# A layer kernel on 8 cores: instruction streams merged at build time by estimated times, elementwise work moved from GpSimd

## The edit

`Mix` now takes one instruction at a time. Each operation carries an estimated duration, each engine an estimated time at which it is free; a generator's instructions are queued, and the merger puts next the side instruction that could start by the time TensorE comes free, else the main stream's. Weights are requested from lists when a slot comes free (`u_fill`, `d_fill`), the first pass takes its gate and up weights in pairs with two more slots, the passes are five of 5, 5, 5, 5 and 2, and the last one runs tile by tile. The norms of the FFNs are side streams. The first x loads stand ahead of the branch, and the later ones wait for weights. In attention and projection all elementwise work leaves GpSimd for VectorE, and some copies and a scale leave VectorE for ScalarE; a free PSUM bank is chosen by the estimated time of its last use. The weights w_in come in nine pieces. The diff, cut to its core:

```diff
-PASSES = [(0, 5), (5, 10), (10, 14), (14, 18), (18, 22)]
+PASSES = [(0, 5), (5, 10), (10, 15), (15, 20), (20, 22)]
...
+    def ready(self, item):
+        return max((d.fin for d in self.want(item).values()), default=0.0)
+
+    def start(self, item):
+        return max(self.free[item[0]], self.ready(item))
...
+        t = max([self.free[eng]] + [d.fin for d in deps.values()])
+        if dma:
+            self.free[eng] = t + (0.55 if eng == "pool" else 0.06)
+            t = self.free[eng]
+            if t > self.dma_free:
+                self.dma_free = min(t, max(self.dma_free, self.free["pe"]))
+            self.dma_free += size / 230e3
+            op.fin = max(t + size / 230e3, self.dma_free) + 2.0
+        else:
+            if table is not None and table != self.table:
+                self.table = table
+                t += 1.28
+            self.free[eng] = t + cost
+            op.fin = t + cost + self.LAT[eng]
...
+            one, two = [S.ops[engname][:S.head[engname]] for S in scheds]
+            assert len(one) == len(two)
+            for a, b in zip(one, two):
+                assert a.val == b.val and not a.deps and not b.deps
+                issue(eng, a)
...
+    def fill(self, s):
+        S = self.S
+        while True:
+            while s.q and callable(s.q[0]):
+                s.q.popleft()()
+            if s.q or s.done:
+                return
+            S.cur = s.q
+            try:
+                r = next(s.gen)
+            except StopIteration:
+                s.done = True
+                r = 0.0
+            S.cur = None
+            if r is None and not s.q:
+                return
 
...
+            now = S.free["pe"]
+            cand = []
+            stuck = True
+            mt = None
+            if m is not None and m.q:
+                mt = S.start(m.q[0])
+                stuck = m.q[0][0] == "pe" and mt > now + 0.1
+            for s in sides:
+                if s.q:
+                    it = s.q[0]
+                    t = S.start(it)
+                    if it[4] and it[0] == "pool":
+                        t = max(t, S.dma_free - 3.0, now - self.AHEAD + 0.5 * (S.free["pool"] > now))
+                    cand.append((t, it[0], s))
+            pick = None
+            ok = [c for c in cand if c[0] <= now + (0.05 if c[1] == "pe" else self.AHEAD)
+                  and (c[2].w is None or stuck or c[2].v <= m.v)]
+            if ok:
+                pick = min(ok, key=lambda c: c[0])[2]
+            elif mt is not None and (not stuck or all(c[0] >= mt for c in cand)):
+                pick = m
+            elif cand:
+                pick = min(cand, key=lambda c: c[0])[2]
+            else:
+                idle += 1
+                assert idle < 3, "all streams blocked"
+                continue
+            idle = 0
+            it = pick.q.popleft()
+            S.put(it)
+            if it[0] == "pe" and pick.w is not None:
+                pick.v += it[6] / pick.w
...
+                i = min(range(len(self.free)), key=lambda j: self.when(self.free[j]))
...
+        c = cols(out) * (4.0 if out is None or lhsT.dtype == F32 else 1.0) * 0.000419
+        S.add("pe", lambda e: e.matmul(out, lhsT=lhsT, rhs=rhs, start=start, stop=stop), reads, writes, cost=c)
...
+        table = {AF.Silu: "silu", AF.Sin: "silu", AF.Ln: "ln", AF.Exp: "ln"}.get(func)
+        S.add("act", lambda e: e.activation(out=out, in_=in_, func=func, **kw), reads, writes, cost=0.17 + cols(out) * 0.00085, table=table)
...
+        c = 0.15 + cols(out) * (0.00205 if eng == "pool" else 0.00106)
+        S.add(eng, lambda e: e.tensor_tensor(out=out, in0=in0, in1=in1, op=op), reads, writes, cost=c)
...
+    def bank_free(b):
+        return max([d.fin for d in BPS[b].readers.values()] + [d.fin for d in BPS[b].writers.values()], default=0.0)
...
-    def load_x(t, parts=1):
+    def load_x(t, parts=1, after=()):
         s = slot_of[t]
         n = 8 // parts
         for i in range(parts):
             dma("sp", H[s][:, i * n:(i + 1) * n, :], dr["x"][t][:, i * n * 512:(i + 1) * n * 512].rearrange("p (c t) -> p c t", c=n),
-                [], BH[s][i * n:(i + 1) * n], ("H", s, i))
-        flag.add(("x", t))
+                list(after), BH[s][i * n:(i + 1) * n], ("H", s, i))
+        setf(("x", t))
 
     cnt = {"wgu": 0, "wd": 0, "sg": 0, "pt": 0, "wo": 0}
...
+    def norms_g(tag, tiles, gcol, prev=None, idx=None):
+        for i in (idx or range(len(tiles))):
+            if prev is not None:
+                yield from wait_for(("gu", prev, i))
+            yield from xn_norm(tag, tiles, i, gcol)
+
+    u_pend, u_free, u_slot = collections.deque(), [0, 1], {}
+    d_pend, d_free, d_slot = collections.deque(), [0, 1, 2], {}
+    WGX = {}
+
+    def u_fill():
+        while u_free and u_pend:
+            tag, which, f = u_pend.popleft()
+            sl = u_free.pop(0)
+            wf, wb = WGU[sl] if sl < 2 else WGX[sl]
+            u_slot[tag, f] = sl, wf.rearrange("p (g c n) -> p g c n", g=2, c=8), wb
+            dma("pool", wf, dr["wgu"][which][f], [], [wb], ("wgu", sl))
+            setf(("wgu", tag, f))
+
+    def d_fill():
+        while d_free and d_pend:
+            tag, which, j, m = d_pend.popleft()
+            sl = d_free.pop(0)
+            d_slot[tag, j, m] = sl
+            dma("pool", WD[sl][0], dr["wd"][which][j, m], [], [WD[sl][1]], ("wd", sl))
...
+        def release(f):
+            sl = u_slot[tag, f][0]
+            if sl < 2:
+                u_free.append(sl)
+            u_fill()
+
...
+            group = 2 if head and j == 0 else 1
+            for fa in range(f0, f1, group):
+                fs = range(fa, min(fa + group, f1))
+                for i in range(nt):
+                    if j == 0:
+                        yield from wait_for(("xn", tag, i))
+                    for f in fs:
+                        yield from unit(f, i, f0)
+                for f in fs:
+                    release(f)
...
+                d_free.append(sl)
+                if j < len(PASSES) - 2 or m < 5:
+                    d_fill()
+        if then is not None:
+            allow(*then)
+        f0, f1 = PASSES[-1]
+        dma("pool", WL[0], dr["wdl"][which], [], [WL[1]], "wl")
+        for i in range(nt):
             for f in range(f0, f1):
...
-            cp(WQK[:, c, :], ps[:, b, :], [BPS[b]], [BWQK])
+            cp(WQK[:, c, :], ps[:, b, :], [BPS[b]], [BWQK], eng="act")
...
-        dma("pool", W_INf, dr["w_in"], [], [BWIN], "w_in")
-        flag.add("w_in")
+        for i in range(9):
...
-        bkv = yield from proj(256)
...
-        tt(KR[:, tk], t1[0], t2[0], ALU.add, [t1[1], t2[1]], [BKR[t]], eng="pool")
+        tt(KR[:, tk], t1[0], t2[0], ALU.add, [t1[1], t2[1]], [BKR[t]], eng="dve")
+        bkv = yield from proj(256)
...
-            ts(dy[:, g, :], ps[:, b2, :], SC[:, C_PSC + g:C_PSC + g + 1], None, ALU.mult, None, [BPS[b2], BSC], [bdy[g]])
+            act(dy[:, g, :], ps[:, b2, :], AF.Copy, [BPS[b2], BSC], [bdy[g]], scale=SC[:, C_PSC + g:C_PSC + g + 1])
...
-                tt(dst[:, lo:528], cur[:, lo:528], cur[:, lo - step:528 - step], ALU.add, [curb], [dstb], eng="pool")
+                tt(dst[:, lo:528], cur[:, lo:528], cur[:, lo - step:528 - step], ALU.add, [curb], [dstb])
...
-                role = "dve" if kb % 7 in (0, 2, 4, 6) else "pool"
-                av, ab = ACC[role], BACC[role]
-                if first[role]:
-                    assert n0 == 0 or t == 0
-                    if n0:
-                        memset(av, 0.0, [ab], eng=role)
-                        tt(av[:, :, n0:512], av[:, :, n0:512], PT[pi][:, :, n0:512], ALU.add, [ab, BPT[pi]], [ab], eng=role)
-                    else:
-                        cp(av, PT[pi], [BPT[pi]], [ab], eng=role)
-                    first[role] = False
+                if kb == 0:
+                    cp(ACC, PT[pi], [BPT[pi]], [BACC])
                 else:
-                    tt(av[:, :, n0:512], av[:, :, n0:512], PT[pi][:, :, n0:512], ALU.add, [ab, BPT[pi]], [ab], eng=role)
+                    tt(ACC[:, :, n0:512], ACC[:, :, n0:512], PT[pi][:, :, n0:512], ALU.add, [BACC, BPT[pi]], [BACC])
...
-            cp(OU, ps[:, 4:6, :], [BPS[4], BPS[5]], [BOU])
-            tt(ACC["dve"], ACC["dve"], ACC["pool"], ALU.add, [BACC["dve"], BACC["pool"]], [BACC["dve"]])
+            cp(OU, ps[:, 4:6, :], [BPS[4], BPS[5]], [BOU], eng="act")
...
+    load_x(0, 4)
+    load_x(1, 2)
+    S.head = {e: len(S.ops[e]) for e in S.ENGS}
...
+    def xs():
+        for k, t in enumerate(first[2:]):
+            yield from wait_for(("wgu", "f1", k))
+            load_x(t, 2, [(WGU[k] if k < 2 else WGU[0])[1]])
+            yield 1.0
+        if late:
+            yield from wait_for(("pass", "f1", 0))
+            load_x(4, 2)
...
+    allow("f1", 0)
+    u_free += [2, 3]
+    WGX.update({2 + i: tile(("wgx", i), P0 + i * 4 * K, 4 * K, BF16) for i in range(2)})
+    mix.side(norms_g("f1", first, C_FFN1))
```

(214 more changed lines are left out.)

161 lines of the change are left out of this document (94 added, 67 removed).

## What the kernel has to compute

```python
h = x                                             # (4, 4096, 1024) f32
h = h + 0.5 * swiglu(rmsnorm(h, ffn1_norm), ffn1_w_gate, ffn1_w_up, ffn1_w_down)   # 1024 -> 2816 -> 1024
z = rmsnorm(h, mix_norm) @ w_in                   # 960 columns
c_q, c_kv, k_rope, z_pool = split(z)              # 256, 128, 64, 512
a = causal latent attention, 4 heads of 128 + 64 rotary, from c_q, c_kv, k_rope
p = trailing means over 2, 4, 8, 16 tokens minus the token, a 128x128 product and a scale for each of 4 groups
h = h + concat(a, p) @ w_out
h = h + 4-head cross attention of rmsnorm(h) into 256 memory tokens
h = h + 0.5 * swiglu(rmsnorm(h, ffn2_norm), ffn2_w_gate, ffn2_w_up, ffn2_w_down)
out = rmsnorm(h, final_norm)
```

## Where the time went without the edit

| | us |
|---|---|
| median of 3 runs | 2181.57 |
| lowest, highest | 2179.07, 2184.45 |
| the profiled execution, time | 2178.5 |
| the profiled execution, span of the slowest core (core 1) | 2176.9 |
| spans of the even cores | 2124.4 to 2128.3 |
| spans of the odd cores | 2168.1 to 2176.9 |
| busy on core 1: TensorE, VectorE, ScalarE, GpSimd | 1910.7, 991.4, 577.5, 341.0 |
| share of TensorE in the chain that ended last | 72% |

### Profiler output for the unedited kernel

How to read it: one execution, slowest core, us unless ns; L and a number is a source line. 1 busy time by engine, 2 the same in 40 slices (tenths; PEclk the granted TensorE clock), 3 DMA queues, 4 the chain that set the end, 5 groups by cost and what they waited for, 6 DMA issues and landing times.

```text
span 2176.9 us, 24288 instructions; the slowest of 8 cores (2124.4 to 2176.9 us)
## 1 busy us (share of the span) xinstructions
PE 1910.7 (88%) x8362; PEld 790.6 (36%) x8362; DVE 991.4 (46%) x1320; ACT 577.5 (27%) x866; POOL 341.0 (16%) x352
## 2 busy tenths in 40 slices
PE   3889998699886899999998686886987998999996
PEld 0234443244331344444443222232323443444442
DVE  2324245645453242424526366566774343433346
ACT  3311101020335201010012453543553442011103
POOL 1000000000000000001000356335650000010010
PEclk9899998899986999999999797898998998999998
DMA  8245333522222222212220000011112012232342
GB/s 215 58 75 95 58 62 87 118 61 42 48 78 68 38 35 39 45 27 47 44 49 1 20 1 10 11 30 29 35 34 68 1 20 39 45 47 46 56 70 117
DMA packets 52223, 112.58 MB, mean 52 GB/s; under 512 B 13440, under 2 KB 29312, under 8 KB 48768
## 3 DMA queue, kind: packets, MB, share of 16 engines
q0 software_dynamic: 30528, 65.78, 18.2%
q1 hardware_dynamic: 21568, 45.16, 6.3%
HBM read 163.05 MB, written 13.63 MB: 81 GB/s over the span
## 4 chain that ended last, share of the span: by engine, by line
PE 72%; DVE 10%; issue 6%; ACT 6%; DMA 3%; POOL 2%; DVEq 0%; ACTq 0%; SPq 0%; POOLq 0%
PE ps L286 72%; DVE arena L292 5%; ACT arena L289 4%; DVE arena L301 4%; POOL arena L292 2%; DMA arena<-pos 2%; DMA arena<-wgu 1%; ACT L289 1%; DVE arena L307 1%; ACT arena L305 0%; DMA arena<-wd 0%; DMA arena<-wo_s 0%; DVE arena L296 0%; DVE arena L298 0%; DVEq L147 0%
## 5 line engine op out<-in xcount | busy, mean ns | idle before, releaser
L286 PE MATMUL ps<-arena 128*128 128x512 bf16 (+2 forms) x8362 | 1910.7, 388 | 255.0 <-ACT arena L289 76.5
L286 PEld LDWEIGHTS ps<-arena 128*128 128x128 bf16 (+1 forms) x8362 | 790.6, 99 | 1374.6 <-issue 570.7
L289 ACT ACTIVATE arena<-ps 128x512 bf16<-128x512 f32 (+5 forms) x500 | 357.8, 725 | 1206.0 <-PE ps L286 1122.6
L292 DVE TENSOR_TENSOR arena<-ps,arena 128x512 bf16<-128x512 f32 (+1 forms) x342 | 233.4, 690 | 745.5 <-PE ps L286 700.8
L301 DVE SCALAR_TENSOR_TENSOR arena<-ps,arena 128x512 f32<-128x512 f32 (+1 forms) x445 | 305.6, 691 | 141.7 <-PE ps L286 134.1
L292 POOL TENSOR_TENSOR arena<-arena 128x1024 f32<-128x1024 f32 (+8 forms) x110 | 214.5, 1954 | 391.1 <-DVE arena L292 303.4
L301 DVE SCALAR_TENSOR_TENSOR arena<-arena 128x512 bf16<-128x512 f32 (+2 forms) x245 | 190.3, 827 | 149.9 <-ACT arena L289 99.8
L292 DVE TENSOR_TENSOR arena<-arena 128x1024 f32<-128x1024 f32 (+5 forms) x148 | 202.2, 1384 | 66.6 <-ACT arena L289 59.2
L289 ACT ACTIVATE arena<-arena 128x512 bf16<-128x512 f32 (+2 forms) x294 | 167.2, 622 | 205.5 <-DVE arena L301 119.0
L313 POOL DMA_DIRECT2D arena<-wgu x66 | 35.3, 537 | 733.7 <-PE ps L286 723.1
L313 POOL DMA_DIRECT2D arena<-wd x120 | 63.6, 538 | 454.1 <-PE ps L286 451.2
(11 more groups left out here) (17 smaller groups left out, 14.6 us busy)
## 6 DMA issues: line engine op xcount, KB each, us to landing
arena<-wgu POOLq DMA_DIRECT2D x66, 512.0 KB, 5.3
arena<-x SPq DMA_DIRECT2D x14, 1024.0 KB, 18.8
arena<-wd POOLq DMA_DIRECT2D x72, 128.0 KB, 5.3
arena<-wd POOLq DMA_DIRECT2D x48, 160.0 KB, 3.3
arena<-wo_s SPq DMA_DIRECT2D x24, 256.0 KB, 2.6
outT<-arena SPq DMA_DIRECT2D x6, 1024.0 KB, 3.9
arena<-w_mkv POOLq DMA_DIRECT2D x8, 512.0 KB, 6.0
tab_s<-arena SPq DMA_DIRECT2D x16, 256.0 KB, 2.3
```

The source lines that it names most:

```text
L286: S.add("pe", lambda e: e.matmul(out, lhsT=lhsT, rhs=rhs, start=start, stop=stop), reads, writes)
L289: S.add("act", lambda e: e.activation(out=out, in_=in_, func=func, **kw), reads, writes)
L292: S.add(eng, lambda e: e.tensor_tensor(out=out, in0=in0, in1=in1, op=op), reads, writes)
```

## Measured

Run time went down by 6.7%.

The changed kernel takes 2036.0 us against 2181.6 us, medians of runs side by side; the ratio is 0.933, with a 95% interval of 0.931 to 0.935. Even cores went from 2124 to 2128 us down to 2002 to 2007 us, odd ones from 2168 to 2177 us down to 2024 to 2032 us.

A forecast was written before the change was run, and what follows sets the result against it. The prediction took TensorE to bound the kernel, at 0.216 us per matmul where fed. 2181.6 - 65 (attention) - 80 (first stretch) - 5 (rest) gave about 2030 us; it predicted 2035 us, range 1950 to 2140.

The forecast's parts named there:

- half of the 177 us of idle and slow time: First FFN and overlapped projections, 0 to 740 us: x loads, norms running ahead and instruction-grain side work win 85 us minus a few.
- a deduction: First stretch, 0 to 740 us: a few us taken off the expected 85 us for the changed down passes.
- 65 us from attention: Attention, 1150 to 1700 us, about 156 us open: scale to ScalarE, faster VectorE sums and merged projection matmuls win 65 us.
- 5 from the rest: The kernel outside the first stretch and attention: perhaps 5 us won.
- merging by instruction should put projection matmuls into the remaining gaps: Attention: projection matmuls fill TensorE's gaps left after the scale and sums move; part of the 65 us, not sized separately.
- The price of a sum: Attention: VectorE sums take an estimated 1300 ns instead of 1850 without GpSimd; 166 sums cost about 216 us instead of 159.
- the estimate was about 370: Attention: VectorE's work after what moves to ScalarE is some 370 us, still below TensorE's 394.
- x loads that no longer compete with the first weights: First stretch, 0 to 740 us: one of the reasons for the expected 85 us, not sized separately.
- The slower case: Attention: misplaced work and VectorE sums at 1850 ns make it 590 us, kernel 2220 us; chance of slower 0.10.

## Looking back

### Why the prediction was right

**The main cause is the merger, and it acts ahead of attention.** With everything changed but the merger, the kernel took 2123.2 us instead of 2036.0. The stretch up to attention's first exponential, which holds the same matmuls in each, takes 1234 us in the kernel before, 1231 with the old merger in the changed kernel and 1136 with the new one; behind it the old merger is 8 us faster. Placing single instructions by the old weights gives 1204 us for that stretch (2083.0 us for the kernel); estimated times bring it to 1136. This is the merger's worth among the new loads and side streams; in the kernel before it was not tried alone, and parts of the gain need each other.

**The time was right because its errors cancel.** The prediction took half of the 177 us of idle and slow time in the first 740 us, 80 us after a deduction; it gave no reason for a half. It expected 65 us from attention and 5 from the rest, together 150. Cut where as many matmuls are done as at its own borders, the first stretch gave 100 us (740 to 640), the one with attention 54 (550 to 496), and the rest lost 9; together 145. That the forecast of 2035 us meets 2036.0 is thus partly luck; that the larger part of the gain lies ahead of attention, and comes with side work placed by the instruction, is what the prediction said.

**How the merger does it.** TensorE's waits ahead of attention, in the kernel before (us in total, times, longest):

```profile
PE ps L286 <- DVE arena L301: 55.4, 44, 7.5
PE ps L286 <- ACT arena L289: 37.6, 17, 19.1
PE ps L286 <- DVE arena L292: 19.3, 11, 3.8
PE ps L286 <- DMA arena<-wgu: 10.8, 2, 8.2
```

with the old merger in the changed kernel:

```profile
PE ps L354 <- ACT arena L358: 78.0, 28, 12.9
PE ps L354 <- DVE arena L372: 43.4, 34, 13.7
PE ps L354 <- DVE arena L362: 17.1, 10, 3.8
```

and after:

```profile
PE ps L403 <- DVE arena L421: 25.7, 24, 4.2
PE ps L403 <- ACT arena L407: 20.8, 14, 3.4
PE ps L403 <- issue: 15.0, 1, 15.0
PE ps L403 <- DVE arena L411: 7.5, 7, 3.5
```

The longest wait for ScalarE in the first two, 19.1 and 12.9 us, and the one of 15.0 us named "issue" in the third are the time to the very first matmul. Without it the waits for ScalarE are 18.5, 65.1 and 20.8 us, and those for VectorE in these lines 74.7, 60.5 and 33.2 us. From before to after it is thus the waits for VectorE that halve, though VectorE carries the same work there (503.7 and 502.2 us); the waits for ScalarE that the other changes brought with the old merger are gone with the new one.

Every engine executes its list in order, so an instruction that is not ready holds up all that stands behind it. One such place can be read directly. For three x tiles of the first FFN's second chunk ScalarE waits for the tile to land, 5 to 9 us each, in the changed kernel under either merger. With the old one TensorE waits along, 32.0 us in three waits, since the norm's matmuls stand next in its list; with single instructions by the old weights 25.8 us; with estimated times at most 2.3 us each, since other matmuls stand there. Another is VectorE's wait for the rotary positions: 29.4 us in eight waits before, 5.6 us in four after. The extreme case is the run that placed whole steps by the time of their first instruction: eight rotary tables stood in a row, TensorE waited 107.9 us at once, and the kernel took 2232.2 us. That in-order blocking explains all of the gain is argued from these rows, not shown place by place.

**Attention: two reasons were given, and one of them gave nothing.** The prediction expected 65 us from faster sums on VectorE and from projection matmuls merged into the gaps. Between attention's first and last exponential it was 41 us, 401 to 360. Moving GpSimd's work to VectorE in the kernel before gives 45 us there by itself (2126.3 us for the kernel); when the changed kernel gives that work back it takes 2064.4 us and loses 27 us there. With the old merger the changed kernel's attention takes 355 us, with the new one 360. So the step that failed is "merging by instruction should put projection matmuls into the remaining gaps": once GpSimd is silent it gave nothing here. TensorE's waits for ScalarE in attention fell from 21.3 us under the old merger to 4.5, but those for VectorE's sums and masks rose from 14.3 to 27.9, and there is a new wait of 11.5 us for weights. Where GpSimd keeps its work the rest of the change does help, 387 us instead of 401, by the merger or by the scale and copies on ScalarE, which no run separates.

**The price of a sum was right in kind, and the work was less than expected.** The prediction took 1300 ns for a sum of 1024 columns with GpSimd silent; it is 1224 ns, against 1865 before. In the stretch that the prediction priced, VectorE had 335 us of work before and has 328 after, although 58 sums and the trailing means came over; the estimate was about 370. It left out that VectorE's other instructions with two inputs in SBUF get faster too: 30 of 128x512 took 44.5 us before and 21.1 after. Before:

```profile
L292 DVE TENSOR_TENSOR arena<-arena 128x1024 f32<-128x1024 f32 x84 | 156.6, 1865 | 26.4 <-ACT arena L289 20.8 <-DVE arena L292 5.0 <-POOL arena L292 0.4
L301 DVE SCALAR_TENSOR_TENSOR arena<-arena 128x512 bf16<-128x512 f32 x30 | 44.5, 1506 | 50.0 <-POOL arena L292 33.2 <-ACT arena L289 16.7
```

After:

```profile
L421 DVE SCALAR_TENSOR_TENSOR arena<-arena 128x512 bf16<-128x512 f32 x30 | 21.1, 731 | 5.2 <-ACT arena L407 4.6
```

The Trainium skill, page "SBUF — State Buffer", section "Who interferes with whom", says that a VectorE instruction with two SBUF inputs contends with GpSimd instructions that read SBUF, and that one with at most one such input does not, outside the two-port modes. The runs agree: the sum of two SBUF tiles goes from 1865 to 1224 ns, the one out of PSUM stays at 687 to 689 ns.

**The start.** The prediction counted x loads that no longer compete with the first weights. With the x loads put back as before, the changed kernel takes 2053.3 us instead of 2036.0, 17 us more, and only odd cores feel it. TensorE does not wait for weights there, though in the kernel before it waited 8.2 us for the first: all of the 41.6 us that it waits in the first 100 us are for ScalarE, which squares x as it lands. Whether x lands late because of the weights was not tried. The first gate product starts at 54.4 us, since the norms of later tiles stand ahead of it. With the change whole it moved only from 34.3 to 29.3 us: with x ahead of the branch the small constants now come behind it, and VectorE waits until 28.3 us for them. With the old merger the start is ahead as well (249 matmuls in the first 100 us instead of 164), but attention begins only 3 us earlier: 85 matmuls are 18 us at 0.216 us each, and the waits of 32 us at the three x tiles alone are more than that.

**The slower case** did not come: VectorE's sums got faster with GpSimd silent, 1224 ns instead of the 1850 ns that it assumed.

### What to carry to other kernels

When several streams share in-order queues, place single instructions, each when it is estimated to start (2036 us here, against 2123 us for whole steps by fixed weights); a rule that looks at the time of a step's first instruction and then places the whole step is worse than fixed weights (2232 us). The estimates were no gain everywhere: from attention on, single instructions by fixed weights were 20 us faster. A helper whose work slows the engine that it helps can be a loss: here one engine does 144 sums in 176 us, where the two did 84 and 58 of them in 157 and 148 us. Measure a gain at a border of equal work: gains of loads and start were real in the first 100 us and gone 1100 us later, until the merger kept them.

### What the runs showed of the hardware

Masks of 128x256 in bf16, both inputs in SBUF, slow down more than the large sums beside GpSimd: 678 ns each with GpSimd at work, 284 ns without, where a sum of 1024 columns goes from 1224 to 1865 ns. GpSimd's own sums of 1024 columns took 2556 ns in attention, in the kernel before as with its work given back in the changed one (2549 ns), so they cost twice what VectorE takes alone, and VectorE's are slower beside them. Before, in attention:

```profile
L292 POOL TENSOR_TENSOR arena<-arena 128x1024 f32<-128x1024 f32 x58 | 148.2, 2556 | 66.7 <-ACT arena L289 60.6 <-POOL arena L292 3.3 <-DVE arena L292 2.6
```

The nine pieces of the projection's input weights go into one buffer, and the program lets each wait for the one before: with the old merger in the changed kernel they were issued 5 to 7 us apart from 449 to 497 us, seven of the eight later ones released by the landing of the last.
